# Long filters in a hybrid encoder: where the first signal's turn and one gated product stand in TensorE's order

### What does this kernel compute?

```python
def fft_conv(u, k_f, bias):
    u_f = jnp.fft.rfft(u32, n=2 * seqlen, axis=1)
    y = jnp.fft.irfft(u_f * k_f[None], n=2 * seqlen, axis=1)[:, :seqlen]
    return (y + u32 * bias.astype(F32)).astype(u.dtype)

def mixer_hyena(p_h, conv_w, ..., bias, w_out):
    v, x1, x2 = jnp.split(short_conv(p_h, conv_w), 3, axis=-1)
    k_f = hyena_filters(...)
    z = x1 * fft_conv(v, k_f[:, 0], bias[0])
    z = x2 * fft_conv(z, k_f[:, 1], bias[1])
    return z @ w_out

# S5, at its end
a_half, g_half = jnp.split(jax.nn.gelu(y) @ w_glu, 2, axis=-1)
y_s = a_half * jax.nn.sigmoid(g_half)
# merged, over the four mixers (A, S5, MLA, Hyena)
merged = gates[0] * y_a + gates[1] * y_s + gates[2] * y_m + gates[3] * y_h
```

### What does the change do?

Two jobs move, on TensorE and in the list that gives out the banks; ScalarE's order follows. The turn of signal 0 comes ahead of the transform of the taps of order 0. The third S5 gate product (`glu`, 2) comes between the turn of signal 1 and its transform, where it stood behind that transform before. VectorE's order is unchanged.

```diff
-HYENA = (jobs_of("mla_o", 0, 1) + jobs_of("kd0", *range(4)) + jobs_of("kn0", 0) + jobs_of("vt0", 0, 1)
+HYENA = (jobs_of("mla_o", 0, 1) + jobs_of("vt0", 0, 1) + jobs_of("kd0", *range(4)) + jobs_of("kn0", 0)
          + jobs_of("vd0", *range(4)) + jobs_of("mla_o", 2, 3) + jobs_of("kd1", *range(4)) + jobs_of("kn1", 0)
-         + [("glu", 0), ("vi0", 0), ("vi0", 1), ("glu", 1)] + jobs_of("vt1", 0, 1) + jobs_of("vd1", *range(4))
-         + jobs_of("glu", *range(2, 6)) + [("vi1", 0), ("glu", 6), ("vi1", 1), ("glu", 7)] + jobs_of("hy_out", *range(4)))
+         + [("glu", 0), ("vi0", 0), ("vi0", 1), ("glu", 1)] + jobs_of("vt1", 0, 1) + [("glu", 2)] + jobs_of("vd1", *range(4))
+         + jobs_of("glu", *range(3, 6)) + [("vi1", 0), ("glu", 6), ("vi1", 1), ("glu", 7)] + jobs_of("hy_out", *range(4)))
...
 # ScalarE
+                signal(0)
                 tap_spectrum(0)
-                signal(0)
                 odd_times(0)
...
 # TensorE
+                turn_signal(0)
                 tap_spectrum(0)
-                turn_signal(0)
                 signal_spectrum(0)
                 mla_out(2)
                 mla_out(3)
...
                 turn_signal(1)
+                glu(2)
                 signal_spectrum(1)
-                for n in range(2, 6):
+                for n in range(3, 6):
                     glu(n)
                 back_in_time(1, 0)
```

### What does the profiler show before the change?

The page is one execution under the profiler, slowest core; times in us unless marked ns, Lnnn a source line. Parts: engine busy times, 40 slices in busy tenths (PEclk is TensorE's granted clock), DMA queues, the critical chain, the costliest instruction groups (busy, mean ns, idle before and its releaser), DMA issues.

```text
span 1479.7 us, 21495 instructions
## 1 busy us (share of the span) xinstructions
PE 1337.8 (90%) x8923; PEld 1042.7 (70%) x8923; DVE 750.4 (51%) x1455; ACT 468.3 (32%) x940; POOL 34.5 (2%) x57
## 2 busy tenths in 40 slices
PE   7999999999999996777699999999999999876677
PEld 6778888866888863444478888888678898543345
DVE  6887987668832330200239868774896224010002
ACT  3633577353101320210044336762620022110002
POOL 7000000000000000000010000000000000000000
PEclk9999999999999998899899999999999999988789
DMA  9754555432276399999955454444204836999984
GB/s 238 189 134 132 181 140 143 106 129 86 83 258 222 143 383 419 421 419 419 379 184 171 113 151 120 138 136 149 93 29 161 336 115 280 408 418 419 421 351 191
DMA packets 168617, 333.26 MB, mean 225 GB/s; under 512 B 39081, under 2 KB 125687, under 8 KB 145730
## 3 DMA queue, kind: packets, MB, share of 16 engines
q1 hardware_dynamic: 165794, 326.65, 61.6%
q0 software_dynamic: 2144, 4.59, 1.3%
q10 hardware_dynamic: 576, 0.57, 0.1%
HBM read 328.76 MB, written 4.06 MB: 225 GB/s over the span
## 4 chain that ended last, share of the span: by engine, by line
PE 69%; DMA 20%; DVE 7%; ACT 2%; issue 1%; SPq 1%; DVEq 0%; ACTq 0%
PE psum L1749 44%; DMA wide<-in_moe_w_up 19%; PE psum L2180 7%; PE psum L1816 2%; PE psum L2114 2%; PE psum L2013 2%; PE psum L1976 1%; PE psum L1839 1%; PE psum L1803 1%; PE psum L2170 1%; PE psum L2209 1%; PE psum L2202 1%; PE psum L2045 1%; PE psum L1850 1%; DVE arena L1332 1%
## 5 line engine op out<-in xcount | busy, mean ns | idle before, releaser
L1749 PE MATMUL psum<-hT,ring 128*128 128x256 f32 x2464 | 542.2, 380 | 1.3 <-DVE hT L1206 1.3
L1749 PEld LDWEIGHTS psum<-hT,ring 128*128 128x128 f32 x2464 | 463.4, 189 | 76.6 <-issue 13.3
L2180 PE MATMUL psum<-wide,arena 128*32 128x256 f32 x1024 | 82.7, 494 | 99.2 <-DMA wide<-in_moe_w_up 99.2
L1640 DVE TENSOR_TENSOR arena<-arena,psum 128x256 f32<-128x256 f32 x16 | 9.8, 610 | 255.6 <-PE psum L2180 255.6
L2180 PEld LDWEIGHTS psum<-wide,arena 128*32 128x32 f32 x1024 | 39.2, 141 | 141.1 <-DMA wide<-in_moe_w_up 104.0
L1749 PE MATMUL psum<-wide,ring 128*128 128x256 f32 x512 | 113.2, 380 | 0.0
L725 ACT ACTIVATE arena<-psum 128x512 f32<-128x512 f32 (+2 forms) x76 | 41.2, 553 | 212.8 <-PE psum L1749 165.5
L1749 PEld LDWEIGHTS psum<-wide,ring 128*128 128x128 f32 x512 | 96.5, 190 | 14.2 <-issue 1.6
L998 ACT ACTIVATE arena<-psum 128x512 f32<-128x512 f32 x32 | 19.1, 597 | 264.2 <-PE psum L2170 264.2
L1332 DVE TENSOR_TENSOR_SCAN arena<-s_col,arena 128x256 f32<-128x256 f32 x128 | 81.1, 675 | 0.1
L1661 DVE COPY rope_t<-psum 128x512 f32<-128x512 f32 x16 | 11.1, 692 | 116.5 <-PE psum L2202 116.5
(11 more groups left out here) (388 smaller groups left out, 1982.0 us busy)
## 6 DMA issues: line engine op xcount, KB each, us to landing
ring<-in_w_in SPq DMA_DIRECT2D x64, 1024.0 KB, 5.8
wide<-in_moe_w_up SPq DMA_DIRECT2D x14, 4096.0 KB, 23.9
ring<-in_moe_w_down SPq DMA_DIRECT2D x48, 1024.0 KB, 18.2
gates<-in_moe_w_gate SPq DMA_DIRECT2D x32, 1024.0 KB, 19.5
ring<-in_s_w_glu SPq DMA_DIRECT2D x8, 1024.0 KB, 5.1
ring<-in_w_mix_out SPq DMA_DIRECT2D x8, 1024.0 KB, 5.0
ring<-in_xa_w_kv SPq DMA_DIRECT2D x8, 1024.0 KB, 7.0
memT<-in_moe_w_down SPq DMA_DIRECT2D x8, 1024.0 KB, 18.3
```

The costliest lines, as they stand in the source:

```text
L1749: ins = pe.matmul(out, w[:, k, c0:c0 + m], rhs[:, k, :], start=k == 0, stop=k == nk - 1)
L2180: ins = pe.matmul(psum[rows, b, 0:FF], hg[:, k, rows], weights(e, k), start=k == 0, stop=k == KT - 1)
```

### What were the times without the change?

| what | value |
|---|---|
| time, median of 3 runs (lowest to highest) | 1482.04 us (1481.33 to 1483.62) |
| time of the profiled execution | 1481.7 us |
| its span | 1479.7 us |
| mean granted TensorE clock | 0.963 |
| busy: TensorE / VectorE / ScalarE | 90% / 51% / 32% of the span |
| the chain that ended last | TensorE 69%, DMA 20%, VectorE 7%, ScalarE 2% |

### Did it help?

Slower: a run takes 0.71% more time than it did.

| what | before | after |
|---|---|---|
| time, median (lowest to highest), 4 runs each | 1482.83 us (1481.33 to 1484.57) | 1493.68 us (1492.84 to 1494.50) |
| ratio of the times, 95% interval | | 1.0071 (1.0059 to 1.0083) |
| time of the profiled execution / its span | 1481.7 / 1479.7 us | 1493.85 / 1491.7 us |
| mean granted TensorE clock | 0.963 | 0.959 |

The change made the kernel slower by 10.9 us. That lies outside the range that was predicted, on its slow side.

The account below looks back on a forecast made before the run. The prediction took TensorE and VectorE to be last by turns in each layer's long filters. It summed 2 x 2.2 us (second move) + 0.9 us (first move) = 5.3 us, giving 1487.3 us, range 1483.5 to 1491.

Parts of the forecast that it names:

- VectorE is last at the first inverse transform: Long filters: the first move frees TensorE ahead of a point where VectorE, running without a gap, is last.
- The strongest way to the other side: VectorE work after the second transform has slack; only removed waits (0.7 us four times) and slow stretch (1.9 us) count: 1477.5 us.
- The first move, 0 us in layer 0 and +0.9 us in layer 1: Taps' spectrum: ScalarE's copies come one turn, about 0.9 us, later; costs 0 in layer 0, +0.9 us in layer 1.
- The second move, 2.2 us in each layer: Second spectrum product and next inverse transform start 2.2 us later in both layers, as the moved product delays VectorE's awaited transform.
- The clock, "may bring a slow clock, 1.7 us each": TensorE's new idle stretches of 2 to 3 us in the filters may bring a slow clock, 1.7 us each; not summed.
- the experts' loads move along and hide nothing: Experts behind the filters: their loads start when TensorE frees their page, so they move along and hide nothing.

### Why was the prediction wrong?

TensorE and VectorE take turns at being last in the long filters, and the measured loss of 10.9 us has two causes. The first: at full clock, both moves make the stretch from the end of the first two MLA products to the last S5 product 3.70 us longer in each layer (64.17 us with TensorE's waits filled by extra products, 60.47 us before in layer 1, which ran at full clock): 7.4 us, by handing VectorE its input later. The second: the half clock behind TensorE's new waits adds 4.6 us (3.02 + 1.60). From this goes the 0.8 us that a slow stretch in layer 0 had cost before (61.26 against 60.47 us). Together 11.2 us of the 12.0 us between the two traces; the other 0.8 us lies outside the filters and was not explained.

Point by point:

- **That VectorE is last at the first inverse transform, and that the moves only free TensorE ahead of it: right.** The first signal's transform lost its 0.69 us wait and its slow stretch, and TensorE waited 2.52 us for VectorE further on. The strongest way to the other side, that only the removed waits and the slow stretch would count, did not come about (its terms, 4 x 0.69 and 1.9 us off 1482.04, give 1477.4 us, not the 1477.5 that it names).
- **The first move, 0 us in layer 0 and +0.9 us in layer 1: right in layer 1, wrong in layer 0.** With this move alone the stretch grew by 0.95 us in layer 1 and by 1.8 us in layer 0. The forecast let layer 0 off because VectorE freed the bank 1.2 us before TensorE needed it for the first inverse transform. At full clock that nearly holds: from the end of the first MLA products to the second turn it took 34.97 us before, 36.60 us after, and 35.12 us with the waits filled. Of the old slow stretch in layer 0 (5.35 us where 3.70 is usual) only 0.8 us had reached the end of the filters, as without it TensorE would have waited for VectorE, as it did for 0.63 us in layer 1. The new one lies behind the wait, at the inverse transform, which took 5.44 us instead of 3.57 (in layer 1, behind the same wait and at full clock, 3.81), and there VectorE waits for TensorE: with this move alone it idled 1.77 us for it, before 0.93. A slow stretch that had cost 0.8 us went, and one that costs 1.6 us came. The move alone took 1486.9 us against 1482.3.
- **The second move, 2.2 us in each layer: right mechanism, too small.** From the second turn to the second inverse transform it was 19.27 us before and 21.9 us after; the term is 2.7 us (2.6 to 2.7), of which the bank that the product now shares with the inverse transform is 0.8 us, as a run with the product in its old bank showed. The 3.46 us product can hide only the 1.16 us between the turn and the transform, in which ScalarE copied; the rest delays the transform, and VectorE, which had idled 1.44 us for it, idled 3.93 to 4.06 us, 2.5 us more where the forecast had 2.2.
- **The clock, "may bring a slow clock, 1.7 us each", left out of the sum: this is the step that failed.** It was treated as a risk when the trace before already showed half clock behind a wait of only 0.69 us. Behind the new 3.5 us waits it came in both layers of both traced kernels that had them, that is 4 times in 4. The new 2.5 us wait stood in three traced kernels, and half clock followed it in layer 0 all three times, in layer 1 never. Giving TensorE extra products inside these waits, 2.3 and 3.2 us of them, brought the clock to 1.00 and the kernel from 1493.68 to 1489.91 us. The term that stood at nothing measured 4.6 us: with it alone the forecast would have been 1491.9 us, beyond the range's upper edge of 1491. With 2.76 us in place of 2.2 in both layers (2.68 up to the inverse transform and 0.08 behind it) it is 1493.0 us, against 1493.68 measured. The 1.7 us that it named for one slow piece was right: half clock made the second inverse transform and the product behind it 1.7 to 1.8 us longer together (3.10 and 4.24 us against 1.95 and 3.62).
- **That the experts' loads move along and hide nothing: right.** From the filters of layer 0 to those of layer 1 it was 662.0 us after and 660.8 us before, so nothing was given back; why it is 1.2 us longer was not tested.

The slow pieces show by their rows that they are clock: the granted clock in pieces of about 4 us cut out of the trace around the inverse transforms of the kernel after (columns: from and to, length, busy times, granted clock, DMA share, GB/s).

```profile
370.20:374.00 3.80, 3.22 (x17) 3.25 (x18) 2.50 (x4) 0.00 (x0) 0.00 (x0) 0.65 0.00 0
400.60:404.60 4.00, 3.25 (x17) 3.26 (x18) 3.83 (x6) 0.00 (x0) 0.00 (x0) 0.68 0.00 0
1099.00:1103.00 4.00, 3.04 (x27) 3.07 (x28) 3.70 (x7) 0.00 (x0) 0.00 (x0) 1.00 0.02 4
1129.00:1133.00 4.00, 3.82 (x18) 3.83 (x19) 3.59 (x7) 0.00 (x0) 0.00 (x0) 0.57 0.02 4
```

Three of the four waits were followed by a slow piece, and those three rows mix the two levels, half clock (1.2 GHz) and full (2.4 GHz). The Trainium skill, page "TensorE: Matmul & The Clock Gate", section "Part 1: The HAM clock gate (the "warmup" mystery)", says that the array's clock knows these two levels, that the slow one is the default and that activity releases it. The run with filled waits agrees: 1.00 where these rows show 0.57 to 0.68.

### What carries over to other kernels?

Before a product is put into a wait, ask how long the wait is and who waits for what stands behind it: a 3.46 us product in a wait of 1.16 us cost 2.7 us, since VectorE was already idle for the transform behind it and last further on. Work that frees an engine ahead of a point where another engine is last buys only a longer wait, and on TensorE a wait may be paid twice, since its next work may run at half clock. Slow pieces belong in the sum as soon as the trace shows one behind a wait as short as those that the change makes.

### What did the runs show of the hardware?

- Adding work made a kernel faster: 5 and 7 products of 0.43 us that nobody reads, in waits of 2.5 and 3.5 us, took 3.8 us off (1493.68 to 1489.91 us, medians of separate sets of runs, one of the six with the extra products at 1494.30; the stretches in the traces became 4.6 us shorter).
- How long TensorE had waited does not by itself tell whether half clock follows. A wait of 0.69 us was followed by it in layer 0 of the kernel before and not in layer 1; one of 2.65 us (the run with the old bank) in layer 1 (first half of the inverse transform 3.38 us) and not in layer 0 (2.05 us). The page and section of the Trainium skill named above say that the point at which matmuls become fast varies from run to run. The pairs above are two layers of one trace each, so no run here shows that variation.
- Half clock also appeared at 20 to 30 us in the traces of three of the five other kernels (granted clock 0.66, 0.83 and 0.83 over those 10 us) and not in those before and after (1.00), though the order of the jobs there is the same in all. The filters of layer 0 then began at 346.42, 344.52 and 344.63 us, against 342.91 to 343.43 us in the four other traces. Whether it comes with the build or with the single execution is not known, as one execution of each was traced; either way such a comparison can be off by up to 3.5 us ahead of the stretch that is studied: compare stretches, not ends.
